# The causal mask of the diagonal score block: an addition on VectorE, or an identity product on TensorE

### What is the reference?

```python
s_s = jnp.einsum('qhgd,hqsd->hgqs', qg, sel[..., 0, :])
p_s = masked_softmax(s_s, ok[:, None])
o_s = jnp.einsum('hgqs,hqsd->qhgd', p_s, sel[..., 1, :])
s_w = jnp.einsum('qhgd,whd->hgqw', qg, kw.astype(f32))
p_w = masked_softmax(s_w, wmask[None, None])
o_w = jnp.einsum('hgqw,whd->qhgd', p_w, vw.astype(f32))
...
def masked_softmax(s, mask):
    s = jnp.where(mask, s, NEG)
    m = jnp.max(s, axis=-1, keepdims=True)
    e = jnp.where(mask, jnp.exp(s - m), 0.0)
    return e / jnp.maximum(jnp.sum(e, axis=-1, keepdims=True), 1e-30)
```

### What was edited?

The two score products of a unit leave their accumulation open. Two further products, the identity times `future`, add the mask into the diagonal columns and close it; the score semaphore is raised by the last of them. VectorE's addition and the drain behind it go.

```diff
                     for h in range(2):
                         lo = h * BD
-                        last = pe.matmul(sc_bank(u, h)[:, 0:w], S.qt[lo:lo + BD, pr * G + g, a * P:(a + 1) * P],
-                                         S.kt[lo:lo + BD, br - 1, pr, 0:w], start=True, stop=True)
+                        pe.matmul(sc_bank(u, h)[:, 0:w], S.qt[lo:lo + BD, pr * G + g, a * P:(a + 1) * P],
+                                  S.kt[lo:lo + BD, br - 1, pr, 0:w], start=True, stop=False, skip_group_check=True)
+                    for h in range(2):
+                        last = pe.matmul(sc_bank(u, h)[:, a * P:w], ident, C("future"), start=False, stop=True,
+                                         skip_group_check=True)
                 last.then_inc(E["sc_mm"], 1)
...
                 both = bank[:, 2 * (u % 2):2 * (u % 2) + 2, :]
-                dve.tensor_tensor(both[:, :, a * P:w], both[:, :, a * P:w], bc(C("future"), 1, 2), ALU.add)
-                dve.drain()
                 if u >= RING:
                     dve.wait_ge(E["exp_ok"], plain(u - RING))
                 dve.tensor_reduce(nm[:, u % RING, :], both[:, :, 0:w], AX.X, ALU.max, negate=True)
```

### What did one profiled run look like?

One profiled execution on the slowest core, in us unless ns is written; L12 is line 12 of the kernel. 1 busy time (PEld: TensorE's weight loads), 2 busy tenths in 40 slices (PEclk: granted clock), 3 DMA queues, 4 the chain that ended last, 5 costly groups with the idle time before them and its releaser, 6 DMA issues. The chain is left out here.

```text
span 2023.9 us, 23652 instructions
## 1 busy us (share of the span) xinstructions
PE 1839.7 (91%) x9119; PEld 1087.3 (54%) x9119; DVE 735.2 (36%) x1614; ACT 431.2 (21%) x956; POOL 186.0 (9%) x294
## 2 busy tenths in 40 slices
PE   5779999999999999997998999859898999999778
PEld 3245646564655465555873447735554454454467
DVE  3212333323242323240102035027773655555332
ACT  1301211221121112110002011225462222223210
POOL 0000110010001000100000000024342111111000
PEclk8869999999999999998998999869899999999879
DMA  9941571255144513545121135540004355444521
GB/s 295 386 180 42 209 249 44 97 195 208 44 146 166 187 68 123 199 154 204 63 84 42 42 83 187 145 137 1 2 1 187 125 218 218 187 187 187 153 79 44
DMA packets 126329, 281.70 MB, mean 139 GB/s; under 512 B 33992, under 2 KB 46734, under 8 KB 119287
## 3 DMA queue, kind: packets, MB, share of 16 engines
q1 hardware_dynamic: 104588, 170.59, 25.2%
q0 software_dynamic: 16384, 109.54, 13.7%
q10 hardware_dynamic: 5268, 0.36, 0.3%
HBM read 227.81 MB, written 60.86 MB: 143 GB/s over the span
## 5 line engine op out<-in xcount | busy, mean ns | idle before, releaser
L1082 DVE SCALAR_TENSOR_TENSOR mlstm_cring<-mlstm_cring,mlstm_cur_old,mlstm_bank 128x512 f32<-128x512 f32 x128 | 87.1, 744 | 223.4 <-PE mlstm_bank L844 223.4
L1369 PE MATMUL proj_bank<-stage,area 128*128 128x512 f32 x320 | 143.0, 606 | 6.3 <-ACT area L1446 6.3
L1571 PE MATMUL sample_bank<-area 128*128 128x508 f32 x256 | 121.3, 610 | 7.2 <-DVE area L1565 7.2
L762 PE MATMUL mlstm_bank<-h,stage 128*128 128x272 f32 x512 | 120.4, 398 | 4.1 <-SPq L650 4.1
L817 PE MATMUL mlstm_bank<-h,stage 128*128 128x272 f32 x512 | 121.2, 395 | 0.0
L1571 PE MATMUL sample_bank<-sample_xt,area 128*128 128x508 f32 x256 | 114.8, 598 | 0.0
L828 PE MATMUL mlstm_bank<-stage,h 128*128 128x512 f32 x256 | 114.1, 599 | 0.0
L762 PEld LDWEIGHTS mlstm_bank<-h,stage 128*128 128x128 f32 x512 | 98.3, 193 | 25.2 <-SPq L650 4.2
L817 PEld LDWEIGHTS mlstm_bank<-h,stage 128*128 128x128 f32 x512 | 96.0, 190 | 27.9 <-issue 9.1
L779 PE MATMUL mlstm_bank<-stage,h 128*128 128x512 f32 x256 | 110.9, 594 | 0.0
L1369 PEld LDWEIGHTS proj_bank<-stage,area 128*128 128x128 f32 x320 | 61.1, 193 | 87.9 <-issue 86.3
(11 more groups left out here) (509 smaller groups left out, 2626.9 us busy)
## 6 DMA issues: line engine op xcount, KB each, us to landing
stage<-in_a_w_in SPq DMA_DIRECT2D x16, 2048.0 KB, 9.6
mlstm_cring<-in_state_C SPq DMA_DIRECT2D x32, 1024.0 KB, 5.5
o_Cs<-mlstm_cring POOLq DMA_DIRECT2D x32, 1024.0 KB, 4.8
stage<-in_a_ada_w SPq DMA_DIRECT2D x4, 2048.0 KB, 15.0
sample_winr<-in_cache_kv_win SPq DMA_DIRECT2D x8, 1024.0 KB, 5.4
o_win_s<-in_cache_kv_win SPq DMA_DIRECT2D x1, 8128.0 KB
stage<-in_w_kv SPq DMA_DIRECT2D x3, 2048.0 KB, 9.0
act_scratch<-mlstm_szt POOLq DMA_DIRECT2D x4, 1088.0 KB, 6.5
```

The costliest lines, as they stand in the source:

```text
L762: last = pe.matmul(o[:, 0:HALF], win[:, 0, k, i * P:(i + 1) * P], S.h[:, k, at:at + HALF], start=(k == 0), stop=(k == KD - 1))
L1082: dve.scalar_tensor_tensor(c, c, cur_old[:, n:n + 1], bank[:, b_big("outer", n * KH + k), :], ALU.mult, ALU.add).then_inc(E["c_new"], 1)
L1369: last = pe.matmul(o, h[:, k, a * P:(a + 1) * P], w[:, k, :], start=(k == 0), stop=(k == KD - 1))
L1571: last = pe.matmul(out, w1[:, c, o * 8 + k, :], xt[:, k // 2, :, k % 2, o:o + M - 1], start=(k == 0 and o == 0), stop=(k == 7 and o == 1))
```

### What were the times without the change?

| | |
|---|---|
| median of 3 executions | 2028.19 us (2023.22 to 2030.3) |
| profiled execution, its own time | 2025.66 us |
| its span | 2023.9 us |
| PE busy | 1839.7 us (91%) |
| DVE (VectorE) busy | 735.2 us (36%) |
| ACT (ScalarE) busy | 431.2 us (21%) |
| POOL (GpSimd) busy | 186.0 us (9%) |
| stretch with the prompt's plain units | about 1350 to 1526 us |
| 1500 to 1526 us: PE, DVE, ACT, POOL busy | 25.62, 20.18, 18.65, 13.92 us |

### What was predicted before the run?

The prediction took TensorE to bound the prompt's attention, with VectorE close behind. Added products 27.5 us less 5 us of recovered waits gave 22 us, so 2028 + 22 = 2050 us, 8 times in 10 between 2033 and 2060.

### Did it help?

New time over old: 1.0084, so slower.

| | before | changed |
|---|---|---|
| median, 6 executions each | 2026.88 us (2023.22 to 2030.3) | 2042.72 us (2037.95 to 2047.02) |
| ratio, with its 95% interval | | 1.0084 (1.0072 to 1.0096), slower by 0.8% |
| profiled execution, its own time | 2025.66 us | 2041.39 us |
| its span | 2023.9 us | 2039.6 us |
| stage, start of the first score product to start of the last group L1790 / L1793 | 1323.64 to 1534.58: 210.9 us | 1318.48 to 1550.46: 232.0 us |

The stage is 21.0 us longer. The span grew by only 15.7 us, because in this execution the stage began 5.2 us earlier, after code that is the same in both kernels; in a second profile of the changed kernel (fifth experiment) that lead did not come again.

What follows compares the result with a forecast made beforehand.

Steps and rivals of the forecast that it cites:

- TensorE bounds the stage, VectorE is close behind: Prompt's attention, 64 masked score units: TensorE's own turn of 2.67 us sets the pace, with VectorE close behind.
- The products cost 27.5 us, 0.43 us in each of 64 units: TensorE's queue, ahead of transposes and values: four added records per unit, 107 ns each, about 0.43 us, 27.5 us in all.
- VectorE, relieved, gives back 5 us of waits: TensorE's 14.9 us of waits for VectorE's copies: a less loaded VectorE gives back a third, 5 us.
- The latency from scores to maximum hardly changes: Each masked unit: the score semaphore rises later by as much as the removed addition took, so this latency hardly changes.
- The sum: Whole kernel: 27.5 - 5 = 22 us, later stages start that much later, so 2028 + 22 = 2050 us.
- The other side, 2008 us, if VectorE paced most units: Masked units: gaps between TensorE's groups absorb the products, about 20 of 27.6 us come off; chance of faster 0.12.

Runs made afterwards that it cites:

- fifth experiment: The changed kernel itself, unaltered, timed and profiled once more against the kernel before: 2046.21 us, ratio 1.0102.

### Why the prediction came out right

The main cause: TensorE's own ordered queue sets the pace of the prompt's attention, and two float32 identity products per unit lengthen each turn of it by 0.50 us at a full clock (from 2.67 to 3.17 us between the scores of the unit of 384 keys and the next). The stage became 21.0 us longer in both profiles of the changed kernel (210.9 to 232.0 and 231.9 us), and the whole kernel went from 2026.88 to 2042.72 us, ratio 1.0084. The same products issued behind the score semaphore, where no other engine waits for them, made the stage 24.0 us longer than it was without any mask, and the kernel took 2045.31 us against 2018.73 us; without any mask the stage was 205.7 us, so the products' place in the queue accounts for 24.0 of the 26.3 us that the changed kernel has over it, and some 2.3 us are left for the path to the maximum.

The prediction was 2050 us, between 2033 and 2060. Step by step:

- **TensorE bounds the stage, VectorE is close behind.** This held. With the addition taken away and nothing put in its place the kernel went only from 2025.42 to 2018.73 us. Of 27.6 us of VectorE's work, 5.2 us came off the stage.
- **The products cost 27.5 us, 0.43 us in each of 64 units.** The mechanism held and the size was too small. Start to start, the products took 38.6 us in the first profile and 37.7 in the second; the transposes' share fell by 5.0 and 6.9 us. That leaves 31 to 34 us. The forecast took 107 ns a record from a row of weight loads. At a full clock the four records take 0.44 us to the next weight loads (1414.26 to 1414.70) but 0.55 us to the next products (1414.81), and the transposes behind them get only 0.07 us shorter (1.03 to 0.96), so the turn grew by 0.50 us; turns of other lengths grew as much (1.37 to 1.87, 2.02 to 2.52, 3.45 to 3.95 us). Over 64 units that is 32 us. A smaller part is the clock: four units of the first profile and two of the second ran at the lower of TensorE's two levels. Between 1355 and 1371 us of the first profile the granted clock was 0.52, close to the 1.2 GHz level of its two (1.2 and 2.4 GHz), after the engine had waited 16.1 us for GpSimd; there the four records held the queue for 1.02 us and not for 0.55, which adds 1.9 and 0.9 us in all:

```profile
1357.89 1.22 PE L1752 MATMUL prompt_bank<-const 128*128 128x128 f32 x4
1358.91 0.85 PE L1769 MATMUL prompt_bank<-const,x 128*128 128x128 f32 x3
```

- **VectorE, relieved, gives back 5 us of waits.** TensorE's waits shrank by 11.9 us in the first profile and 7.3 in the second, from 37.1 to 25.2 and 29.8 us. The amount was too small and the reason only half right. With the addition kept beside the products, so that VectorE had as much to do as before, the waits shrank just as much, to 27.5 us. Taking the addition away with no products added was worth 4.6 us of TensorE's waits for VectorE's copies; taking it away with the products in place was worth 2.3 us of the stage (234.2 to 231.9 us). The rest came with TensorE's longer turns, which I read as covering the others' delays.
- **The latency from scores to maximum hardly changes.** This held: in the unit of 384 keys the maximum began 1.47 us after the scores before (1440.47 to 1441.94) and 1.60 us after (1413.41 to 1415.01). It would have mattered little: with the products issued where the maximum doesn't wait for them, the stage was still 24.0 us longer than without a mask.
- **The sum.** The two sizes that were too small offset each other: 27.5 - 5 = 22.5 in place of 31 to 34 less 7 to 12 and some 1 to 3 us of smaller differences, 21.0 us. The forecast owes part of its closeness to that. It counted from 2028 us, the median of three executions; that of six was 2026.88. The whole kernel grew by less than the stage, by 15.8 us (2026.88 to 2042.72) and on another chip by 18.9 us (2027.3 to 2046.21); where the rest went is open, and that stages behind start exactly so much later is not shown.
- **The other side, 2008 us, if VectorE paced most units.** With neither addition nor products the kernel took 2018.73 us, 6.7 us less than the kernel before on that chip and not 20. So a mask that cost TensorE nothing would still not have reached 2008.

The rows ahead of the result that decided it were the starts of TensorE's groups: scores at 1440.47, transposes at 1441.31, values at 1442.34 and scores again at 1443.14, with no wait for data between them. TensorE works through its list in the written order, and what is put into that list delays all that stands behind it. The Trainium skill's "TensorE: Matmul & The Clock Gate", "Step-by-step: what each phase is for", says that products stay in program order and only weight loads are pulled ahead. The trace agrees: in the changed kernel the products of the mask at 1414.26 stand between the scores at 1413.41 and the transposes at 1414.81 as written, and the transposes' loads begin at 1414.70, under the mask's products.

### What carries over to other kernels?

Before work is moved to another engine, look at one turn of the loop on the engine that is to receive it: if its groups follow each other without a wait for data, each moved record adds its length, less what the engine's own waits absorb (here 32 us became 21.0), and the relief elsewhere becomes waiting (VectorE's wait for the scores went from 18.7 to 69.6 us). Take the price from the start of one group of products to the start of the next, for the same type and shape and at the clock of each stretch, and not from the mean of weight loads: that gave 0.43 us a unit where the turn grew by 0.50. An operand that is exact enough in bf16 makes the same move nearly free: with the identity and the mask table in bf16 the kernel took 2024.49 us (0.9995 of the kernel before) against 2042.72 and 2046.21 us with float32 (1.0084 and 1.0102).

### What I had not expected of the hardware

- A bf16 product accumulates into a score group that float32 products opened, and a pair of 128 columns held the queue for 0.12 us against 0.55 us for the float32 pair, 4.6 times less, where the halved number of records alone (2 in place of 4) would suggest 2 times. The Trainium skill's "FP8 and Floating Point Precision", "TensorE Precision Notes", says that a true float32 product takes four passes through the array. The trace agrees only roughly: counted to the next products the float32 pair took 4.6 times as long as the bf16 pair, and counted by what it added to the turn about 6 times (0.50 against 0.08 us).
- Adding work to TensorE shortened its waits for others from 37.1 to 27.5 us with all other engines as loaded as before (the run with both products and addition). A wait in the trace is a difference of two paths; it is not time that is lost for good, nor all to be had by speeding up the engine it names.
